# Two of the three down projections of each SwiGLU layer by seven products per quad, in chunks of 8, 6 and 8 planes

### What does this kernel compute?

```python
def swiglu(x, w_gate, w_up, w_down):
    return (jax.nn.silu(x @ w_gate) * (x @ w_up)) @ w_down
...
for i in range(DEPTH):
    ...
    x = x + y                                            # the mixer's output
    x = x + swiglu(rms_norm(x, g_ffn[i]), w_gate[i], w_up[i], w_down[i])
return rms_norm(x, g_final)
```

### Which lines change?

The chunks become 8, 6 and 8 planes. In the first two chunks of each layer the down projection is made by seven products for a quad (2 output planes by tiles p and p + 3), over half of the chunk's planes each: 4 matmuls a product in the chunk of 8 planes, 3 in the chunk of 6. There are 12 quads in a chunk. VectorE adds every one of the seven products to X. The products need sums of the down weights, made by GpSimd, and sums of the hidden values, in the buffers HS: those of p = 0 are made by VectorE, those of p = 1 and 2 by GpSimd. The sums of activations that HS held are saved to memory once a layer, and loaded back after each such down projection. Hidden values and down weights are now fp16.

```diff
-FF_GROUPS = [list(range(0, 6)), list(range(6, 14)), list(range(14, 22))]
+FF_GROUPS = [list(range(0, 8)), list(range(8, 14)), list(range(14, 22))]
...
+SEVEN = (0, 1)
+DOWN_QUADS = [(mp, p) for p in range(NPR) for mp in range(NCH // 2)]
+DOWN_FIRST = [("u1", 0), ("v1", 0), ("w", 0), ("u1", 1), ("u2", 0), ("v1", 1), ("v2", 0), ("u3", 0),
+              ("u2", 1), ("w", 1), ("u4", 0), ("v2", 1), ("u3", 1)]
+DOWN_LATER = [("u1", 0), ("v1", 0), ("u4", -1), ("u2", 0), ("w", 0), ("v2", 0), ("u3", 0)]
+def down_order():
+    out = [(what,) + DOWN_QUADS[n] for what, n in DOWN_FIRST]
+    for n in range(2, len(DOWN_QUADS)):
+        out += [(what,) + DOWN_QUADS[n + back] for what, back in DOWN_LATER]
+    return out + [("u4",) + DOWN_QUADS[-1]]
...
+            def down_product(gi, what, mp, p):
+                key = (l, gi, mp, p)
+                (a0, a1), (b0, b1) = tiles[p], tiles[p + NPR]
+                n = a1 - a0
+                w1, w2 = weight("down", l, gi, 2 * mp), weight("down", l, gi, 2 * mp + 1)
+                sums, hs = WS[:, down_set(gi, mp), mp % 2], HS[l, p]
+                half = len(FF_GROUPS[gi]) // 2
+                low, high, made = slice(0, half), slice(half, 2 * half), "dsum_v" if p == 0 else "dsum_p"
+                first = what in ("w", "u1", "v1")
+                if first:
+                    last_read = {"w": "w", "u1": "u4", "v1": "v2"}[what]
+                    bank[("down_" + what[0],) + key] = take(("down_part",) + key + (last_read,))
+                b = bank[("down_" + what[0],) + key]
+                if what == "u1":
+                    pe.wait_ge(*at("prod", l, filled(gi, 0, False), p))
+                    lhs, rhs = w1[:, low], SF[:, low, a0:a1]
+                elif what == "w":
+                    pe.wait_ge(*at("prod", l, filled(gi, 1, False), p))
+                    lhs, rhs = w1[:, high], SF[:, high, a0:a1]
+                elif what == "v1":
+                    pe.wait_ge(*at(made, l, gi, p, 1))
+                    pe.wait_ge(*at("dwsum", l, gi, mp, 1))
+                    lhs, rhs = sums[:, 0], hs[:, 0]
+                elif what == "u2":
+                    pe.wait_ge(*at("down_part", *key, "u1"))
+                    pe.wait_ge(*at(made, l, gi, p, 2))
+                    pe.wait_ge(*at("dwsum", l, gi, mp, 2))
+                    lhs, rhs = sums[:, 1], hs[:, 1]
+                elif what == "v2":
+                    pe.wait_ge(*at("down_part", *key, "v1"))
+                    pe.wait_ge(*at("dwsum", l, gi, mp, 4))
+                    pe.wait_ge(*at("prod", l, filled(gi, 1, True), p + NPR))
+                    lhs, rhs = sums[:, 2], SF[:, high, b0:b1]
+                elif what == "u3":
+                    pe.wait_ge(*at("down_part", *key, "u2"))
+                    pe.wait_ge(*at(made, l, gi, p, 3))
+                    pe.wait_ge(*at("dwsum", l, gi, mp, 3))
+                    lhs, rhs = w2[:, low], SF[:, low, b0:b1]
+                else:
+                    pe.wait_ge(*at("down_part", *key, "u3"))
+                    pe.wait_ge(*at(made, l, gi, p, 4))
+                    lhs, rhs = w2[:, high], hs[:, 2]
+                for k in range(half):
+                    mm = e.matmul(ps[:, b, 0:n], lhsT=lhs[:, k, :], rhs=rhs[:, k, :], start=first and k == 0,
+                                  stop=k == half - 1, skip_group_check=not first)
+                mm.then_inc(*done("down_" + what, *key))
...
+                if gi in SEVEN:
+                    for what, mp, p in down_order()[:-1]:
+                        down_product(gi, what, mp, p)
+                elif gi < 2:
                     for m in range(NCH):
                         w = weight("down", l, gi, m)
...
+            def hidden_sum(gi, what):
+                half, hs = len(FF_GROUPS[gi]) // 2, HS[l, 0]
+                low, high = slice(0, half), slice(half, 2 * half)
+                (a0, a1), (b0, b1) = tiles[0], tiles[NPR]
+                if what == 1:
+                    dve.wait_ge(*at("up_u4", l, FF_GROUPS[gi][-1] // 2, 0))
+                    dve.wait_ge(*at("hsave0", l))
+                    dve.wait_ge(*at("prod", l, filled(gi, 0, True), NPR))
+                    out, one, less = hs[:, 0, low], SF[:, low, b0:b1], SF[:, low, a0:a1]
+                elif what == 2:
+                    dve.wait_ge(*at("dsum_v", l, gi, 0, 1))
+                    dve.wait_ge(*at("prod", l, filled(gi, 1, True), NPR))
+                    out, one, less = hs[:, 1, low], SF[:, high, b0:b1], hs[:, 0, low]
+                elif what == 3:
+                    dve.wait_ge(*at("dsum_v", l, gi, 0, 1))
+                    dve.wait_ge(*at("prod", l, filled(gi, 1, True), NPR))
+                    out, one, less = SF[:, low, b0:b1], SF[:, high, b0:b1], SF[:, low, b0:b1]
+                else:
+                    dve.wait_ge(*at("dsum_v", l, gi, 0, 2))
+                    out, one, less = hs[:, 2, low], SF[:, high, a0:a1], hs[:, 1, low]
+                e.tensor_tensor(out=out, in0=one, in1=less, op=ALU.subtract).then_inc(*done("dsum_v", l, gi, 0, what))
+            def add_down(gi, before, what, mp, p):
+                key = (l, gi, mp, p)
+                m = 2 * mp + (what in ("u4", "v1", "u3"))
+                c0, c1 = tiles[p if what in ("u1", "w", "u4") else p + NPR]
+                dve.wait_ge(*at(*before))
+                if what in ("w", "u3", "v2"):
+                    dve.wait_ge(*at("down_part", *key, {"w": "u1", "u3": "v1", "v2": "u2"}[what]))
+                dve.wait_ge(*at("down_" + what, *key))
+                e.tensor_tensor(out=X[:, m, c0:c1], in0=X[:, m, c0:c1], in1=ps[:, bank[("down_" + what[0],) + key], 0:c1 - c0],
+                                op=ALU.add).then_inc(*done("down_part", *key, what))
...
+                last = gi in SEVEN and 2 * jp + 1 == FF_GROUPS[gi][-1]
                 if not begun:
                     add_part("sum11", "copy11", "gate", "11", "w", jp, p)
                 add_part("sum11", "copy11", "up", "11", "w", jp, p)
+                if last and p == 1:
+                    hidden_sum(gi, 1)
+                    hidden_sum(gi, 2)
                 add_part("sum22", "copy22", "gate", "22", "u3", jp, p)
...
+                if last and p == 1:
+                    hidden_sum(gi, 4)
+                    hidden_sum(gi, 3)
...
+        def down_sums(l, gi, mp):
+            last = FF_GROUPS[gi][-1] // 2
+            pool.wait_ge(*at("up_u4", l, last if mp >= 2 else last - 1, NPR - 1))
+            half = len(FF_GROUPS[gi]) // 2
+            low, high = slice(0, half), slice(half, 2 * half)
+            sums = WS[:, down_set(gi, mp), mp % 2]
+            n1, n2 = PIECE_NO["down", l, gi, 2 * mp], PIECE_NO["down", l, gi, 2 * mp + 1]
+            pool.wait_ge(*at("w%d" % (n1 % NW), n1))
+            pool.wait_ge(*at("w%d" % (n2 % NW), n2))
+            w1, w2 = WF[:, n1 % NW], WF[:, n2 % NW]
+            e.tensor_tensor(out=sums[:, 0, low], in0=w2[:, low], in1=w2[:, high],
+                            op=ALU.add).then_inc(*done("dwsum", l, gi, mp, 1))
+            pool.wait_ge(*at("dwsum", l, gi, mp, 1))
+            e.tensor_tensor(out=sums[:, 1, low], in0=sums[:, 0, low], in1=w1[:, low],
+                            op=ALU.subtract).then_inc(*done("dwsum", l, gi, mp, 2))
+            pool.wait_ge(*at("dwsum", l, gi, mp, 2))
+            e.tensor_tensor(out=sums[:, 2, low], in0=w1[:, high], in1=sums[:, 1, low],
+                            op=ALU.subtract).then_inc(*done("dwsum", l, gi, mp, 4))
+            e.tensor_tensor(out=w2[:, low], in0=w1[:, low], in1=w2[:, low],
+                            op=ALU.subtract).then_inc(*done("dwsum", l, gi, mp, 3))
...
             if piece[0] == "up" and piece[2] % 2:
                 weight_sums(*piece[1:2], piece[2] // 2)
+            if piece[0] == "down" and piece[2] in SEVEN:
+                _, l, gi, m = piece
+                if m == 3:
+                    down_sums(l, gi, 0)
+                    down_sums(l, gi, 1)
+                elif m == 4:
+                    for what in (1, 3, 2):
+                        hidden_sum(l, gi, 1, what)
+                elif m == 7:
+                    hidden_sum(l, gi, 1, 4)
+                    down_sums(l, gi, 2)
+                    down_sums(l, gi, 3)
+                    for what in (1, 2, 4, 3):
+                        hidden_sum(l, gi, 2, what)
...
+        def keep_tile_sums(l):
+            for p in range(NPR):
+                for what in (1, 2, 4):
+                    sp.wait_ge(*at("hsum", l, p, what))
+                n = TILES[l][p][1] - TILES[l][p][0]
+                e.dma_start(out=HSD[l, p, :, 0:12 * n], in_=HS[l, p][:, :, :, :].rearrange("p a b c -> p (a b c)")
+                            ).then_inc(*landed("hsave%d" % p, l))
+            for gi in SEVEN:
+                for p in range(NPR):
+                    sp.wait_ge(*at("hsave%d" % p, l))
+                    sp.wait_ge(*at("down_u4", l, gi, NCH // 2 - 1, p))
```

(91 more changed lines are left out.)

### Where does the old version spend its time?

One profiled execution on the slowest core, in us unless ns is written; L12 is line 12 of the kernel. 1 busy time (PEld: TensorE's weight loads), 2 busy tenths in 40 slices (PEclk: granted clock), 3 DMA queues, 4 the chain that ended last, 5 costly groups with the idle time before them and its releaser, 6 DMA issues.

```text
span 1417.1 us, 27424 instructions; the slowest of 8 cores (1414.1 to 1417.1 us)
## 1 busy us (share of the span) xinstructions
PE 1372.9 (97%) x8774; PEld 812.6 (57%) x8774; DVE 864.2 (61%) x1611; ACT 619.7 (44%) x1246; POOL 365.4 (26%) x457
## 2 busy tenths in 40 slices
PE   5899999999999999999999999999999999999997
PEld 1345555666666666666656444456666666666655
DVE  2766566776655554455577457778665665456655
ACT  3522223435215540255445678863521552045565
POOL 1000001033044412333101222213315430335115
PEclk9999999999999999999999999999999999999999
DMA  8459334031232232223624998863122222222235
GB/s 198 128 66 149 45 46 61 12 50 23 38 45 31 38 50 34 31 39 51 67 27 65 142 136 134 135 98 60 24 40 44 38 46 47 38 31 44 38 79 190
DMA packets 62825, 94.16 MB, mean 66 GB/s; under 512 B 15680, under 2 KB 31680, under 8 KB 62656
## 3 DMA queue, kind: packets, MB, share of 16 engines
q0 software_dynamic: 45696, 68.86, 33.5%
q1 hardware_dynamic: 16992, 23.54, 6.9%
HBM read 148.96 MB, written 14.30 MB: 115 GB/s over the span
## 4 chain that ended last, share of the span: by engine, by line
PE 90%; DVE 3%; issue 2%; DMA 2%; ACT 2%; SPq 0%; POOL 0%; DVEq 0%; ACTq 0%; POOLq 0%
PE ps L615 36%; PE ps L542 26%; PE ps L525 11%; PE ps L747 8%; PE ps L566 4%; DMA X<-xT 1%; DVE H L1126 1%; PE ps L809 1%; PE ps L774 1%; PE ps L814 1%; PE ps L503 1%; PE ps L715 1%; DMA WR<-wp 0%; PE ps L499 0%; DVE HF L1126 0%
## 5 line engine op out<-in xcount | busy, mean ns | idle before, releaser
L542 PE MATMUL ps<-SB,WR 128*128 128x374 bf16 (+7 forms) x2496 | 389.2, 317 | 0.7 <-DVE X L1126 0.7
L542 PEld LDWEIGHTS ps<-SB,WR 128*128 128x128 bf16 x2496 | 240.0, 97 | 146.9 <-issue 1.2
L1182 DVE TENSOR_TENSOR X<-X,ps 128x374 f32<-128x374 f32 (+7 forms) x336 | 177.7, 532 | 157.1 <-PE ps L542 157.1
L615 PE MATMUL ps<-HF,WF 128*128 128x352 f16 (+2 forms) x1440 | 241.1, 316 | 0.1
L1514 POOL DMA_DIRECT2D WR<-wp x170 | 90.4, 533 | 557.1 <-PE ps L615 196.4
L952 ACT ACTIVATE G<-ps 128x352 f32<-128x352 f32 (+2 forms) x180 | 84.5, 473 | 281.5 <-PE ps L615 253.4
L525 PE MATMUL ps<-H,WR 128*128 128x448 bf16 (+1 forms) x960 | 192.0, 358 | 8.8 <-DVE H L1126 8.4
L1214 DVE TENSOR_TENSOR G<-G,ps 128x352 f32<-128x352 f32 (+2 forms) x180 | 90.9, 530 | 165.1 <-PE ps L615 111.6
L615 PEld LDWEIGHTS ps<-HF,WF 128*128 128x128 f16 x1440 | 139.3, 97 | 82.6 <-issue 1.0
L615 PE MATMUL ps<-HS,WS 128*128 128x352 f16 (+2 forms) x960 | 158.1, 317 | 0.1
L525 PEld LDWEIGHTS ps<-H,WR 128*128 128x128 bf16 x960 | 93.6, 98 | 106.2 <-issue 22.3
(11 more groups left out here) (123 smaller groups left out, 1465.5 us busy)
## 6 DMA issues: line engine op xcount, KB each, us to landing
WR<-wp POOLq DMA_DIRECT2D x154, 256.0 KB, 5.4
WF<-wp POOLq DMA_DIRECT2D x80, 256.0 KB, 4.8
X<-xT SPq DMA_DIRECT2D x8, 448.0 KB, 12.0
X<-xT SPq DMA_DIRECT2D x4, 896.0 KB, 17.2
Bscr<-REP SPq DMA_DIRECT2D x1, 3072.0 KB, 36.4
WR<-wp POOLq DMA_DIRECT2D x16, 192.0 KB, 4.3
WA<-wp POOLq DMA_DIRECT2D x8, 256.0 KB, 7.7
X<-xT SPq DMA_DIRECT2D x8, 225.0 KB, 8.4
```

Of the source, the lines that this page charges most:

```text
L542: mm = e.matmul(ps[:, b, 0:n], lhsT=w[:, k, :], rhs=src[:, k, c0:c1], start=k == 0, stop=k == npl - 1)
L615: mm = e.matmul(ps[:, b, 0:n], lhsT=lhs[:, k, :], rhs=rhs[:, k, :], start=first and k == 0, stop=k == 3, skip_group_check=not first)
L1182: e.tensor_tensor(out=X[:, m, c0:c1], in0=X[:, m, c0:c1], in1=ps[:, bank[(kind,) + key + (m, ti)], 0:c1 - c0], op=ALU.add).then_inc(*done( ...
```

### How long did it take before?

| what | us |
|---|---|
| median of three runs (lowest, highest) | 1419.17 (1418.53, 1419.21) |
| the profiled execution | 1418.63 |
| its span on the slowest core (all cores: 1414.1 to 1417.1) | 1417.1 |
| TensorE matmul busy | 1372.9 (97%) |
| VectorE busy | 864.2 (61%) |
| ScalarE busy | 619.7 (44%) |
| GpSimd busy | 365.4 (26%) |
| matmuls of the down and convolution output line, L542 (x2496) | 389.2 |

### What was predicted before the run?

TensorE, busy 97% of the span, was taken to bound the kernel. Matmuls saved less VectorE's charges, 25.8 - 5.0 - 2.6 = 18.2 us, gave 1401 us, between 1394.5 and 1409, with faster at 0.95.

### What happened to the run time?

New time over old: 1.0121, so slower.

The changed kernel takes 1436.45 us at the median (1435.53 to 1437.43) against 1419.04 before: a ratio of 1.0121, 95% interval 1.0108 to 1.0134. It is slower by 17 us where some 18 us less was forecast.

The account below looks back on a forecast made before the run.

Parts of the forecast that it names:

- The saving: Down projections of the first two chunks: 588 matmuls instead of 672 a layer, 13.3 us in layer 0, 12.5 in layer 1.
- The price of the sums: Hidden sums: VectorE's four at p = 1 take 0.9 us each, 1.8 at the longest; GpSimd's about 3.4 us each.
- The way to the other side: GpSimd's sums slow down, VectorE falls behind in all four chunks, some 7 us of stalls each: about 1421 us; slower had 0.03.
- Stalls of 1.3 us a layer: VectorE's four sums at p = 1, with late multiplies at the chunk's start, were charged 1.3 us a layer.
- 2.5 us a layer: Three-plane down projection: seven additions take 3.2 us against 3.3 us of matmuls, so lags return as stalls; 2.5 us a layer charged.

### Why was the prediction wrong?

The main cause of the slower time is that GpSimd's sums of hidden values, 2 to 3.6 us each, hold up the VectorE instructions with both operands in SBUF that run beside them. With these sums cut to a third or a quarter of their length, and nothing else changed, the kernel took 1408.7 us instead of 1436.45: 27.7 us, more than the whole forecast gain of 25.8 us in matmuls.

- **The saving: 84 matmuls fewer a layer, worth 25.8 us.** Right in the count and within 1% in the pace. 168 are gone, and the first four-plane projection ran 332 matmuls in 52.85 us, 0.159 us each, against 0.158 before.
- **The price of the sums: GpSimd's were counted only against GpSimd's own queue, VectorE's at 0.9 us each or 1.8 at the longest.** This step failed. It had no term for VectorE being held up by GpSimd, and its one bound came from a trace in which GpSimd's instructions were short: there the longest of 180 multiplies took 1.52 us, beside weight sums of 1.15 to 1.84 us. The hold lasts as long as GpSimd's instruction. With sums of 3.0 to 3.6 us, multiplies that take 0.54 us alone took 2.89 and 1.83 us, and VectorE's own sum 3.75 instead of 0.93; at the second chunk's end a multiply took 3.48 us. Neighbours with an operand in PSUM kept their 0.53 us. The Trainium skill (SBUF — State Buffer, section "Who interferes with whom") states: "A DVE instruction with two SBUF inputs contends with a GpSimd instruction that reads SBUF", and it lets the order of issue decide which of the two blocks while the other runs to its end. With that rule the trace agrees in the ends: the held multiplies end 0.4 us behind GpSimd's instruction. Who went first cannot be told from recorded starts: the multiply of 3.48 us is recorded at 541.24, before GpSimd's sum at 541.36, and it still ended behind that sum and the next instruction, at 544.72.
- **The way to the other side: GpSimd's sums slow down as its longest instructions did, VectorE falls behind, and the kernel takes 1421 us.** The second half came about, for another reason. GpSimd's sums took 2.9 to 3.6 us at 1496 elements, where 3.4 was estimated. It was VectorE that was slowed, and through it TensorE, in the steps ahead of each down projection (85.7 us instead of 80.0) and at its start, where the product u2 waits for the first addition.
- **Stalls of 1.3 us a layer, for VectorE's sums and late multiplies.** Mis-sized. The steps ahead of the first projection lost 5.7 us in layer 0 and 4.1 in layer 1, and that projection ran over in layer 1 too (52.3 us against 49.5 with the short sums). Part of it is the clock: behind the stall at 400 us the granted clock averaged 0.72 for 6 us and four matmuls took 1.44 us instead of 0.8. The prediction had nothing for this; in all, the short sums took 6.7 us off the duration of the same matmuls and 19.8 us off TensorE's idle time.
- **2.5 us a layer, because VectorE is as full as TensorE with three planes.** Right in mechanism, too high in size. With the short sums, 83 additions ran without a pause in 40.57 us, 0.489 us apart and not 0.46, and the projection took 40.9 us in layer 0 and 39.4 in layer 1, which is 1.3 and 2.2 us over TensorE's own pace. Moving all hidden sums to VectorE took 1423.1 us: better than having GpSimd in the way, but still 0.4% slower than before the change.
- **Not in the sum: the next chunk's weights.** A quad is a pair of output planes by a pair of tiles p. The quads go through all output planes for p = 0, then p = 1, then p = 2, and give no slot of weights back until p = 2. With the short sums the twelve steps of the last chunk still took 111.0 and 105.2 us with the waits at their start, against 106.7 and 100.3. Quads ordered by output planes, with GpSimd's sums for p = 2 made sooner, removed the waits for weights on all cores, though the slowest core then waited 4.1 us for the old activation sums to come back (1406.7 us). Cutting the loads of those old sums to a twelfth changed nothing beyond the noise (1408.2 us), so it is the order of the quads and sums and not this traffic.
- **Not in the sum: PSUM banks.** 24 fewer banks are dealt out in layer 0, and where seven banks are in turn, this shifts which comes next. Layer 1's plain products then waited 3.5 us for one bank instead of 1.1. Advancing the counter by 24 brought the stretch from 34.5 back to 30.4 us.

By stage, the changed kernel ran some 44 us over the pace without stalls (18.6 in layer 0, 21.4 and 4.1 in layer 1), and the short sums took away 24 of them. Of the 20 that stayed, the last chunks' steps have 8, the banks 4, VectorE's pace with three planes 3 to 4, and the steps ahead of the projections 4. That a shorter GpSimd instruction ends the long multiplies (3.48 to 1.52 us at most) is shown. What GpSimd's longer queue costs besides was not changed by itself; TensorE's waits for weights and their sums, where it would show, fell by only 2.1 us (9.2 to 7.1).

### What carries over to other kernels?

Before work is given to GpSimd, list VectorE's instructions with both operands in SBUF that run in the same stretch: each may be held for the full length of the GpSimd instruction, so the hold seen beside short instructions is no bound for long ones. Put GpSimd's long instructions where VectorE works from PSUM, or make them shorter. The run with short sums did less work as well; whether the same work in more and shorter instructions gains as much, no run here shows. A saving in matmuls is only as good as the engine that takes their results: count additions at the spacing of a long unbroken row (0.49 us here), and look at what the new order of loops does to the weights' slots and to the rotation of banks.

### What did the runs show of the hardware that was not expected?

- A VectorE multiply recorded as starting 0.12 us before a GpSimd sum was held until behind it and the instruction after it (3.48 us instead of 0.54). In layer 1 one recorded 0.11 us before took 2.56 us. A VectorE sum recorded 0.23 us before was not held (0.93 us).
- GpSimd is held as well: its sums of 1496 elements took 3.58 and 3.54 us beside VectorE's sums of the same kind and 2.87 us beside additions from PSUM.
- Idle gaps of TensorE of 0.7, 0.35 and 2.2 us lay before matmuls at half pace (1.44 us for four instead of 0.8), while gaps of 0.9, 0.3 and 2.1 us at the same place in layer 1 cost no pace.
- The additions from PSUM to X, 0.53 us long, start 0.46 us apart in rows of two to four and 0.49 us apart in rows of 77 or 83.
